# Cross-attention and router on unscaled rows, with the norm's factor applied to the scores and the logits

## The chip, the cores and the metric

The kernel runs on one core of one Trainium2 chip. The metric is the device time of one launch in microseconds, the median of several runs. Three runs of the kernel before took 2564.76 us (2563.63 to 2566.18).

## The reference, cut to what matters

One layer of an encoder trunk for 2048 rows of 1024 numbers, all in float32: a gated short convolution, a cross-attention into 256 memory rows (4 heads), and an expert-choice mixture of 16 experts. Each of the last two reads rows that are divided by their own root mean square.

```python
def rms_norm(x, g):
    y = xf * lax.rsqrt(jnp.mean(xf * xf, axis=-1, keepdims=True) + RMS_EPS)
    return (y * g.astype(jnp.float32)).astype(x.dtype)

# in memory_cross_attention(xn, memn, ...), xn = rms_norm(h, norm_xattn)
scores = jnp.einsum('bshd,bmhd->bhsm', q, k).astype(jnp.float32) * XATTN_HEAD_DIM ** -0.5
p = jax.nn.softmax(scores, axis=-1).astype(v.dtype)
# in expert_choice_moe(xn, router, ...), xn = rms_norm(h, norm_ffn)
probs = jax.nn.softmax((xn @ router).astype(jnp.float32), axis=-1)
aff, idx = lax.top_k(jnp.swapaxes(probs, 1, 2), cap)
xe = xn[bidx, idx]
```

The factor `rsqrt(mean(x*x)+eps)` is one number per row, so scores and logits are linear in it: multiplying the row by it, or the row's scores and logits, gives the same values up to rounding.

## The kernel before

Every product is made of three TensorE passes on halves of float32 numbers: a number is split into a high part (`_hi`, written by ScalarE) and the rest (`_lo`, written by VectorE), and `product` issues hi*hi, hi*lo and lo*hi (lines 197 to 199). Weights come in strips of 1 MB (`w_raw`, four slots), which ScalarE (L85) and VectorE (L90) split into `w_hi` and `w_lo` (three slots each). The program has two blocks, `front` and `back`; `front` ends and `back` begins with a barrier of all five engines. Each engine has its own instruction list, and a hand-written order of semaphore waits ties the lists together.

`front` has three stages. First the memory rows are turned into the two tables `query_by_keys` and `values_by_output`; early in it ScalarE's DMA queue loads small vectors (the norm gains, the convolution taps, the router). Then `conv_tile` runs over four tiles of 512 rows. Then `attend_tile(i, n, last)` runs over the same four tiles; tiles alternate between the buffers `h` and `vin` (`tiles[n]`), two in a hardware loop and two written out. The last stage is the one that the change touches. In one of its tiles:

- PE turns the tile's normalised rows (`turn_rows`, L1090: 32 transposes of 128x128 from `xn` into PSUM, 8 blocks of columns). ScalarE copies them out times the gain (`turned_hi`, L581, into `act_hi`), VectorE writes the rest (`turned_lo`, L835, into `act_lo`). From these PE makes the scores.
- VectorE takes each row's maximum (`row_max`, L871), ScalarE the exponentials (L605), VectorE scales them (L883), PE turns them (L1137) and multiplies by `values_by_output`. `add_half` (L812) adds the result to the tile in two halves of 512 columns, two instructions each.
- ScalarE squares and sums the rows (`half_squares`, L563), `rms` computes the factor `rstd` on VectorE (L817, L818, L203 to L207) with ScalarE's square root in between (L568). VectorE writes the rows times factor and gain to `xn` (L918), POOL stores the sum (L423, `residual`) and these rows (L426, `normed_rows`), and PE turns the rows again (L1090) for the router: ScalarE writes `q_hi` (L639), VectorE `q_lo` (L927).
- PE meanwhile makes the convolution's output product for the next tile, which `add_half` adds to that tile's x. Then come the router's 24 matmuls with 16 outputs, the copy of the logits to SBUF (L647), four small transposes (L1174), and VectorE's read of them (`read_logits`, L863) with a softmax over 16 experts (L943 to L950).
- At the end of a tile the same norm is computed for the next tile: squares, `rms`, then `scale_rows` (three blocks of rows on VectorE, L828, the fourth on ScalarE, L574) into `xn`, on which the next tile's `turn_rows` waits.

The last tile has no next one: there PE has nothing between its last attention product and the router. POOL's part of a tile is the two stores, then a wait until both have landed (`stored`, L428), also in the last tile. `xn` shares its memory with the exponentials `pr`; `rows_free` says that the store of `xn` has landed. SP loads the strips in order, and after strip 3 of a tile the next tile's convolution values (L357), which overwrite `tiles[1 - n]`.

Of the kernel before, what the change touches and what calls it, by code (L numbers as in the profile page):

```python
# [26 lines left out]
ALU = mybir.AluOpType  # L27
# [107 lines left out]
def build(nc, x, mem, norm_mix, norm_xattn, norm_mem, norm_ffn, norm_final, conv_w_in, conv_w, conv_w_out,  # L135
# [27 lines left out]
    gains = sb("gains", [P, 3, KB])  # L163
# [7 lines left out]
    stat = sb("stat", [P, 68])  # L171
# [38 lines left out]
    def front():  # L210
# [54 lines left out]
        at_squares, at_var, at_root, at_chain, at_rstd = (  # L265
            sem("at_squares"), sem("at_var"), sem("at_root"), sem("at_chain"), sem("at_rstd"))
        rows_vector, rows_scalar = sem("rows_vector"), sem("rows_scalar")
# [18 lines left out]
        ss_b = stat[:, 64:68]  # L286
        r_tmp = r_buf[:, :]
# [5 lines left out]
        BODY_CHAIN = 6 + 6 + 4 + 5  # L293
# [15 lines left out]
        with nc.Block() as block:  # L309
            @block.sync  # L310
            def _(sp):
# [38 lines left out]
                def attend_tile(i, n, last):  # L350
                    for s in range(8 if last else NS):
# [16 lines left out]
            def _(pool):  # L368

                pool.sem_inc(v_free, 1)  # L370
                pool.sem_inc(r_free, 1)
                pool.memset(ones[:, :], 1.0).then_inc(const_step, 1)
# [47 lines left out]
                def attend_tile(i, n, last):  # L420
# [3 lines left out]
                    pool.wait_ge(rows_vector, i * (2 * TB - 1) + (2 * TB - 1))  # L424
# [15 lines left out]
            def _(act):  # L440
# [79 lines left out]
                act.wait_ge(consts_loaded, 6 * STEP)  # L520
# [49 lines left out]
                def scale_rows(n, i):  # L570

                    act.wait_ge(at_rstd, i + 1)
                    t = TB - 1
                    act.activation(xn[:, t, :], tiles[n][:, t, :], ACT.Copy,  # L574
                                   scale=rstd[:, t:t + 1]).then_inc(rows_scalar, 1)

# [13 lines left out]
                scale_rows(0, 0)  # L590
# [3 lines left out]
                def attend_tile(i, n, last):  # L594
# [20 lines left out]
                    split(4)  # L615
                    exponents(0)
# [30 lines left out]
                    act.activation(logits_t, bank(1 if last else 0, 0)[0:E, :], ACT.Copy).then_inc(logits_out, 1)  # L647
# [10 lines left out]
            def _(dve):  # L658
# [156 lines left out]
                def rms(chain, count, number):  # L815
# [5 lines left out]

                def scale_rows(n, before_last=None):

                    dve.sem_inc(at_rstd, 1)
                    for t in range(TB - 1):
                        if t == 2 and before_last is not None:
                            before_last()
                        dve.tensor_scalar(xn[:, t, :], tiles[n][:, t, :], rstd[:, t:t + 1], None, ALU.mult).then_inc(  # L828
                            rows_vector, 1)
# [16 lines left out]
                rms(Chain(dve, at_chain), 2 * TB, 1)  # L846
                scale_rows(0)
# [909 lines left out]
```

## Time and profile before

| | |
|---|---|
| median of three runs | 2564.76 us |
| the profiled execution | 2557.83 us, of which its span is 2556.1 us |
| PE, DVE, ACT, POOL busy | 93%, 53%, 40%, 7% of the span |
| attention stage | about 725 to 1304 us of the span |
| granted clock of TensorE, mean | 0.963 |

A time in a row is microseconds from the start of the span. A busy PE says nothing of idle places of a few microseconds, so the stage has to be read in order of time. In a row of the timeline, the bracket at the end gives how long the engine stood idle before it and whose work ended that.

### The profile page before, as it was taken

How to read it: one execution, taken by the hardware profiler on the slowest of the kernel's cores; microseconds unless marked ns; L12 is line 12 of the kernel's file. 1: busy time of each engine (PE TensorE's matmuls, PEld its weight loads, DVE VectorE, ACT ScalarE, POOL GpSimd, SP SyncE). 2: the span in 40 equal slices, each digit the busy share in tenths (PEclk: the TensorE clock that was granted, in tenths of full speed). 3: DMA queues.
4: the chain of work that ended last, by engine and by line, in shares of the span. 5: the costliest groups of instructions: out<-in, count | busy, mean ns of one | idle time of the engine just before them, and what ended most of it. 6: DMA issues, size and time to landing. Idle time of an engine off the chain costs nothing. (4 is left out here: it accounts for less than half of the span.)

```text
span 2556.1 us, 29750 instructions
## 1 busy us (share of the span) xinstructions
PE 2366.9 (93%) x11942; PEld 2000.3 (78%) x11943; DVE 1365.0 (53%) x1605; ACT 1022.0 (40%) x1191; POOL 170.7 (7%) x143
## 2 busy tenths in 40 slices
PE   7999999999989999999933999999999999999991
PEld 7878888887778788787823888888888888888881
DVE  5344434444344555454365666666666666666564
ACT  4532322222143443444321545444545454454452
POOL 0000000000000000000001011111111111100101
PEclk9999999999999999999965999999999999999995
DMA  7642434343323417142032566666666666666657
GB/s 256 252 161 99 148 116 144 103 148 127 134 87 131 165 51 263 67 185 96 1 140 83 174 218 214 218 214 215 218 214 216 220 211 202 204 214 214 215 189 263
DMA packets 266128, 433.70 MB, mean 170 GB/s; under 512 B 15088, under 2 KB 146192, under 8 KB 266048
## 3 DMA queue, kind: packets, MB, share of 16 engines
q1 hardware_dynamic: 240064, 362.37, 41.3%
q0 software_dynamic: 18560, 69.58, 9.0%
q10 hardware_dynamic: 7424, 0.61, 0.3%
q8 instruction: 59, 0.97, 0.2%
q14 instruction: 21, 0.17, 0.0%
HBM read 372.62 MB, written 59.92 MB: 169 GB/s over the span
## 5 line engine op out<-in xcount | busy, mean ns | idle before, releaser
L90 DVE TENSOR_TENSOR w_lo<-w_raw,w_hi 128x2048 fp32r<-128x2048 f32 x300 | 687.4, 2292 | 661.1 <-ACT w_hi L85 659.5
L85 ACT ACTIVATE w_hi<-w_raw 128x2048 fp32r<-128x2048 f32 x300 | 574.4, 1915 | 696.1 <-PE ps L199 598.9
L1701 PE MATMUL ps<-act_hi,w_hi 128*128 128x512 f32 x1024 | 359.2, 395 | 4.6 <-DVE act_hi L1562 2.7
L1701 PE MATMUL ps<-act_lo,w_hi 128*128 128x512 f32 x1024 | 360.4, 398 | 2.3 <-DVE xs L1605 2.3
L197 PE MATMUL ps<-w_hi,q_hi 128*128 128x512 f32 x800 | 314.2, 393 | 3.5 <-DVE vin L1575 1.4
L199 PE MATMUL ps<-w_hi,q_lo 128*128 128x512 f32 x800 | 311.8, 390 | 0.0
L198 PE MATMUL ps<-w_lo,q_hi 128*128 128x512 f32 x800 | 311.7, 390 | 0.0
L1702 PE MATMUL ps<-act_hi,w_lo 128*128 128x256 f32 x1024 | 287.9, 281 | 0.0
L1702 PE MATMUL ps<-act_lo,w_lo 128*128 128x256 f32 x1024 | 286.5, 280 | 0.0
L1701 PEld LDWEIGHTS ps<-act_lo,w_hi 128*128 128x128 f32 x1024 | 192.5, 188 | 51.9 <-issue 5.0
L1701 PEld LDWEIGHTS ps<-act_hi,w_hi 128*128 128x128 f32 x1024 | 192.7, 188 | 51.0 <-issue 7.3
L197 PE MATMUL ps<-w_hi,act_hi 128*128 128x512 f32 x512 | 201.1, 393 | 2.6 <-DVEq L774 2.6
L199 PE MATMUL ps<-w_hi,act_lo 128*128 128x512 f32 x512 | 200.3, 391 | 0.0
L198 PE MATMUL ps<-w_lo,act_hi 128*128 128x512 f32 x512 | 200.2, 391 | 0.0
L197 PE MATMUL ps<-act_hi,w_hi 128*128 128x512 f32 (+1 forms) x512 | 188.4, 368 | 12.7 <-DVE act_lo L677 6.3
L1702 PEld LDWEIGHTS ps<-act_hi,w_lo 128*128 128x128 f32 x1024 | 194.9, 190 | 0.0
L1702 PEld LDWEIGHTS ps<-act_lo,w_lo 128*128 128x128 f32 x1024 | 193.4, 189 | 0.0
L199 PE MATMUL ps<-act_hi,w_lo 128*128 128x512 f32 (+1 forms) x512 | 187.7, 367 | 0.0
L198 PE MATMUL ps<-act_lo,w_hi 128*128 128x512 f32 (+1 forms) x512 | 187.6, 366 | 0.0
L197 PEld LDWEIGHTS ps<-w_hi,q_hi 128*128 128x128 f32 x800 | 150.2, 188 | 36.8 <-DVE vin L1575 1.7
L199 PEld LDWEIGHTS ps<-w_hi,q_lo 128*128 128x128 f32 x800 | 150.3, 188 | 31.3
L198 PEld LDWEIGHTS ps<-w_lo,q_hi 128*128 128x128 f32 x800 | 150.4, 188 | 30.3
(238 smaller groups left out, 3033.1 us busy)
## 6 DMA issues: line engine op xcount, KB each, us to landing
w_raw<-in_moe_w_gate SPq DMA_DIRECT2D x64, 1024.0 KB, 4.8
w_raw<-in_moe_w_up SPq DMA_DIRECT2D x64, 1024.0 KB, 4.8
w_raw<-in_moe_w_down SPq DMA_DIRECT2D x64, 1024.0 KB, 5.0
w_raw<-in_conv_w_in SPq DMA_DIRECT2D x48, 1024.0 KB, 5.1
w_raw<-in_conv_w_out SPq DMA_DIRECT2D x16, 1024.0 KB, 11.4
w_raw<-query_by_keys SPq DMA_DIRECT2D x16, 1024.0 KB, 6.3
w_raw<-values_by_output SPq DMA_DIRECT2D x16, 1024.0 KB, 4.9
h<-in_x SPq DMA_DIRECT2D x6, 2048.0 KB, 10.1
```

The source lines that it names most:

```text
L85: act.activation(self.hi[split], self.raw[raw], ACT.Copy).then_inc(self.hi_done, 1)
L90: dve.tensor_tensor(self.lo[split], self.raw[raw], self.hi[split].bitcast(F32), ALU.subtract).then_inc(self.lo_vector, 1)
L197: pe.matmul(o, lhs[0], rhs[0], start=first, stop=False)
L198: pe.matmul(o, lhs[0], rhs[1], start=False, stop=False)
L199: return pe.matmul(o, lhs[1], rhs[0], start=False, stop=last)
L1701: pe.matmul(o, hi[:, k, c], xt[n][:, k, :], start=k == 0, stop=False)
L1702: last = pe.matmul(o[:, 0:CAP], lo[:, k, c], xt[n][:, k, 0:CAP], start=False, stop=k == KB - 1)
```

## The change

- `turn_rows` reads `tiles[n]` itself and not `xn`. The transposes at a tile's start wait for `add_half` alone. `scale_rows` is gone from both engines, with the semaphores `at_rstd` and `rows_scalar`.
- The scores are unscaled. `row_max` has a small VectorE multiply behind each of its four reductions, and the exponentials take `rstd` as their scale.
- The factor for the router gets its own place, `rstd3`. The rows for the router take the gain `norm_ffn` in the copies out of PSUM (L639 and L927 before), and `read_logits` multiplies by `rstd3`. One more small load, the gain by columns, stands in ScalarE's DMA queue.
- `rows_free` is now waited for by ScalarE ahead of the exponentials. SP waits for the tile's first 8 blocks of transposes before it loads the convolution values.
- In the last tile the first half of the router's transposes comes as soon as the first half of the columns is added. The row's factor is computed after the router's halves are written, and the rows to be stored (`norm_rows`) come after the softmax.

```diff
@@ SP, attend_tile
                         if s == 3 and not last:
                             sp.wait_ge(tile_free, i + 1)
+                            sp.wait_ge(turned, i * 24 + KB)
                             sp.dma_start(v_tiles[1 - n], ...).then_inc(v_loaded, STEP)
@@ POOL, attend_tile
-                    pool.wait_ge(rows_vector, i * (2 * TB - 1) + (2 * TB - 1))
+                    pool.wait_ge(rows_vector, i * TB + TB)
@@ ACT
-                for n, gain in enumerate((norm_mix, norm_xattn)):
+                for n, gain in ((0, norm_mix), (1, norm_xattn), (3, norm_ffn)):
                     act.dma_start(gains[:, n, :], gain[0].rearrange("(k p) -> p k", p=P),
...
-                scale_rows(0, 0)
                 turned_hi(0)
...
                                     act.activation(pr[:, hd, t, :], scores_bank(half, t)[:, hh, :], ACT.Exp,
-                                                   bias=neg_max[:, hd, t:t + 1],
+                                                   bias=neg_max[:, hd, t:t + 1], scale=rstd[:, t:t + 1],
...
+                    act.wait_ge(rows_free, i + 1)
                     exponents(0)
...
-                    half_squares(n, 1, i * 4 + 4)
-                    take_root(i * 2 + 2)
-                    if last:
-                        prime(act, primer, 3, ACT.Exp)
+                    if not last:
+                        half_squares(n, 1, i * 4 + 4)
+                        take_root(i * 2 + 2)
                     for k in range(KB):
                         act.wait_ge(turned, i * 24 + (2 * KB + k + 1))
-                        act.activation(q_hi[:, k, :], bank(1 - k // 4, k % 4), ACT.Copy).then_inc(n3_hi, 1)
+                        act.activation(q_hi[:, k, :], bank(k // 4 if last else 1 - k // 4, k % 4), ACT.Copy,
+                                       scale=gains[:, 3, k:k + 1]).then_inc(n3_hi, 1)
+                    if last:
+                        half_squares(n, 1, i * 4 + 4)
+                        take_root(i * 2 + 2)
+                        prime(act, primer, 3, ACT.Exp)
...
                     if not last:
-                        act.wait_ge(rows_free, i + 1)
-                        scale_rows(1 - n, i + 1)
                         turned_hi(i + 1)
@@ DVE
-                rms(Chain(dve, at_chain), 2 * TB, 1)
-                scale_rows(0)
+                rms(Chain(dve, at_chain), 2 * TB, 1, rstd)
                 turned_lo(0)
...
+                            dve.tensor_tensor(part, part, rstd[:, 2 * j:2 * j + 2].unsqueeze(1).to_broadcast([P, 2, 2]),
+                                              ALU.mult).then_inc(maxed, 1)
...
-                        dve.wait_ge(rows_free, i + 1)
-                        scale_rows(1 - n, read_logits)
+                        read_logits()
                         turned_lo(i + 1)
                     else:
+                        rms(chain, i * 16 + 16, i * 2 + 2, rstd3)
                         read_logits()
...
                     dve.sem_inc(probs_done, 1)
+                    if last:
+                        norm_rows()
@@ PE, attend_tile
-                    pe.wait_ge(rows_vector, i * (2 * TB - 1) + (TB - 1))
-                    pe.wait_ge(rows_scalar, i + 1)
-                    turn_rows(0, 0)
+                    pe.wait_ge(added, i * 8 + 2)
+                    turn_rows(n, 0, 0)
                     pe.wait_ge(added, i * 8 + 4)
                     pe.wait_ge(logits_read, i + 1)
-                    turn_rows(1, 1)
+                    turn_rows(n, 1, 1)
...
+                    if last:
+                        pe.wait_ge(added, i * 8 + 6)
+                        turn_rows(n, 0, 0)
+                        pe.wait_ge(added, i * 8 + 8)
+                        turn_rows(n, 1, 1)
```

PE, between the first and the second tile of the stage, before. The L1174 rows are the transposes of the logits, the L197 row is the first product of the next tile's scores.

```order
L1174 MATMUL ps<-ident,junk 128x16 [waits logits_out,at_added]
L1174 MATMUL ps<-ident,junk 128x16 x3
L1090 MATMUL ps<-ident,xs 128x128 [waits rows_scalar,rows_vector]
L1090 MATMUL ps<-ident,xs 128x128 x15
L1090 MATMUL ps<-ident,xs 128x128 [waits logits_read,at_added]
L1090 MATMUL ps<-ident,xs 128x128 x15
L197 MATMUL ps<-w_hi,act_hi 128x512 [waits n1_lo,front_strip_lo_vector]
```

The same place now:

```order
L1176 MATMUL ps<-ident,junk 128x16 [waits logits_out,at_added]
L1176 MATMUL ps<-ident,junk 128x16 x3
L1091 MATMUL ps<-ident,vin 128x128 [waits at_added]
L1091 MATMUL ps<-ident,vin 128x128 x15
L1091 MATMUL ps<-ident,vin 128x128 [waits logits_read,at_added]
L1091 MATMUL ps<-ident,vin 128x128 x15
L197 MATMUL ps<-w_hi,act_hi 128x512 [waits n1_lo,front_strip_lo_vector]
```

The order on PE is the same; the transposes read the tile (`vin`) and have lost their waits for the scaled rows.

VectorE (DVE), from the last step of the factor to the end of `front` in the last tile, before. The L927 row writes the router's low parts, L863 reads the logits, L943 to L950 are the softmax, L918 the rows for the store.

```order
L207 TENSOR_TENSOR stat<-stat 128x4 [waits at_chain]
L918 SCALAR_TENSOR_TENSOR xs<-vin,stat,gain_row 128x1024 [waits at_chain]
L918 SCALAR_TENSOR_TENSOR xs<-vin,stat,gain_row 128x1024 x3
L927 TENSOR_TENSOR q_lo<-ps,q_hi 128x512 [waits n3_hi] x8
L863 COPY r_buf<-ps 128x64 [waits r_free,logits_turned]
L943 TENSOR_REDUCE stat<-r_buf 128x4 [waits logits_read]
L944 TENSOR_TENSOR r_buf<-r_buf,stat 128x64 [waits at_chain]
L947 TENSOR_REDUCE stat<-r_buf 128x4 [waits r_exp]
L948 RECIPROCAL stat<-stat 128x4 [waits at_chain]
L949 TENSOR_TENSOR r_buf<-r_buf,stat 128x64 [waits at_chain]
L950 COPY probs<-r_buf 128x64 [waits at_chain]
L309 UNCONDITIONAL_BRANCH [waits at_chain]
```

The end of the same list now, from the last step of the factor on:

```order
L207 TENSOR_TENSOR stat<-stat 128x4 [waits at_chain]
L851 TENSOR_TENSOR r_buf<-ps,stat 128x64 [waits r_free,logits_turned,at_chain]
L942 TENSOR_REDUCE stat<-r_buf 128x4 [waits logits_read]
L943 TENSOR_TENSOR r_buf<-r_buf,stat 128x64 [waits at_chain]
L946 TENSOR_REDUCE stat<-r_buf 128x4 [waits r_exp]
L947 RECIPROCAL stat<-stat 128x4 [waits at_chain]
L948 TENSOR_TENSOR r_buf<-r_buf,stat 128x64 [waits at_chain]
L949 COPY probs<-r_buf 128x64 [waits at_chain]
L911 SCALAR_TENSOR_TENSOR xs<-vin,stat,gain_row 128x1024 [waits at_chain]
L911 SCALAR_TENSOR_TENSOR xs<-vin,stat,gain_row 128x1024 x3
L310 UNCONDITIONAL_BRANCH
```

The four row instructions of 1024 columns went from ahead of the router's low parts to the very end; the low parts now stand ahead of the factor.

ScalarE's (ACT) DMA queue early in `front`, now:

```order
L462 DMA gains<-in_norm_mix 128x8x1
L462 DMA gains<-in_norm_xattn 128x8x1
L462 DMA gains<-in_norm_ffn 128x8x1
L465 DMA taps<-in_conv_w 128x8x1 x3
L467 DMA gain_row<-in_norm_ffn 128x1024
```

The third row is new; before, the queue went from `in_norm_xattn` to the three taps.

## Rows read from the trace of the kernel before

**Rows 1.** The waits of PE, 780 to 1310 us: total, times, longest.

```profile
PE ps L1090 <- DVE xs L918: 10.6, 1, 10.6
PE ps L1090 <- DVE xs L828: 3.7, 3, 1.2
```

**Rows 2.** Timeline, PE at the first attention tile: start, duration.

```profile
732.59 6.57 PE L1090 MATMUL ps<-ident,xs 128*128 128x128 f32 x32 [7.79 <-DVE xs L828]
738.91 0.48 PE L197 MATMUL ps<-w_hi,act_hi 128*128 128x512 f32 x1
```

**Rows 3.** Timeline, DVE and ACT at the same place.

```profile
724.84 2.36 DVE L812 TENSOR_TENSOR h<-ps,h 128x1024 f32<-128x1024 f32 x2 [6.58 <-PE ps L199]
...
730.14 0.16 DVE L207 TENSOR_TENSOR stat<-stat 128x4 f32<-128x4 f32 x1
```

**Rows 4.** Timeline, PE at the second and third attention tile.

```profile
885.37 5.30 PE L1090 MATMUL ps<-ident,xs 128*128 128x128 f32 x32 [1.25 <-DVE xs L828]
...
1035.25 0.39 PE L1174 MATMUL ps<-ident,junk 16*128 16x16 f32 x4 [0.77 <-ACT junk L647]
1036.88 3.71 PE L1090 MATMUL ps<-ident,xs 128*128 128x128 f32 x32 [1.25 <-DVE xs L828]
```

**Rows 5.** Timeline, DVE at the third tile: eight low parts.

```profile
1038.30 5.36 DVE L835 SCALAR_TENSOR_TENSOR act_lo<-ps,gains,act_hi 128x512 fp32r<-128x512 f32 x8 [1.47 <-ACT act_hi L581]
```

**Rows 6.** Timeline, PE from the last attention product into `back`.

```profile
1292.16 4.99 PE L1090 MATMUL ps<-ident,xs 128*128 128x128 f32 x32 [10.55 <-DVE xs L918]
1296.90 0.48 PE L197 MATMUL ps<-q_hi,r_hi 128*16 128x512 f32 x1
...
1306.86 0.45 PE L1650 MATMUL ps<-ident,probs 128*128 128x128 f32 x1 [3.06 <-PEq L309]
```

**Rows 7.** Timeline, DVE in the same stretch.

```profile
1281.64 2.35 DVE L812 TENSOR_TENSOR vin<-ps,vin 128x1024 f32<-128x1024 f32 x2 [19.40 <-PE ps L199]
...
1287.14 4.87 DVE L918 SCALAR_TENSOR_TENSOR xs<-vin,stat,gain_row 128x1024 f32<-128x1024 f32 x4
...
1305.63 0.20 DVE L950 COPY probs<-r_buf 128x64 f32<-128x64 f32 x1
```

**Rows 8.** Timeline, ACT in the same stretch.

```profile
1282.90 0.63 ACT L563 ACTIVATE junk<-vin 128x512 uint8<-128x512 f32 x1 [19.20 <-DVE vin L812]
...
1287.40 0.20 ACT L119 ACTIVATE primer<-primer 128x1 f32<-128x1 f32 x1
1293.28 0.60 ACT L639 ACTIVATE q_hi<-ps 128x512 fp32r<-128x512 f32 x1 [5.67 <-PE ps L1090]
...
1302.75 0.59 ACT L647 ACTIVATE junk<-ps 16x512 f32<-16x512 f32 x1 [4.72 <-PE ps L199]
```

**Rows 9.** Timeline, POOL's last row store, and SP's last store.

```profile
1292.58 0.74 POOL L426 DMA_DIRECT2D normed_rows<-xs  x1 [7.27 <-DVE xs L918]
...
1305.91 0.36 SPq L364 DMA_DIRECT2D normed_rows<-r_buf  x1
```

**Rows 10.** Issue to landing: the last row store (L426), the last sum store (L423).

```profile
DMA to landing us min/median/max: 8.8/8.8/8.8
...
DMA to landing us min/median/max: 7.0/7.0/7.0
```

**Rows 11.** By line, ScalarE's DMA queue: issue time ns min/median/max, first and last start.

```profile
L462 ACTq DMA_DIRECT2D taps<-in_conv_w x3: 3187/4133/8087, 16.3 to 28.6; - x3
L465 ACTq DMA_DIRECT2D r_raw<-in_moe_router x1: 1359/1359/1359, 32.4 to 32.4; - x1
```

**Rows 12.** Timeline, strip 3 of the first stage: split on DVE, first use on PE.

```profile
35.86 2.29 DVE L90 TENSOR_TENSOR w_lo<-w_raw,w_hi 128x2048 fp32r<-128x2048 f32 x1 [13.49 <-ACT w_hi L85]
...
40.11 0.28 PE L197 MATMUL ps<-act_hi,w_hi 128*128 128x256 f32 x1
```

**Rows 13.** Timeline, second attention tile: strip 4 asked for by SP, split by ACT.

```profile
861.47 0.36 SPq L77 DMA_DIRECT2D w_raw<-values_by_output  x1
912.56 1.92 ACT L85 ACTIVATE w_hi<-w_raw 128x2048 fp32r<-128x2048 f32 x1 [8.96 <-PE ps L199]
```

More of the change, by code:

```diff
@@ L286, in front @@
         ss_b = stat[:, 64:68]
+        rstd3 = stat[:, 68:72]
         r_tmp = r_buf[:, :]
@@ L813, in add_half, with rms @@
                                           ALU.add).then_inc(added, 1)
-                def rms(chain, count, number):
+                def rms(chain, count, number, rstd):
                     dve.wait_ge(at_squares, count)
@@ L820, in rms @@
                     refine_rstd(dve, chain, rstd, root, var, tmp, tmp2)
[L822 to L829, printed above, removed]
                 def turned_lo(i):
@@ L862, in read_logits @@
                         dve.wait_ge(r_free, i + 1)
-                        dve.tensor_copy(r_tmp, bank(0 if last else 1, 0)[:, 0:TB * E]).then_inc(logits_read, 1)
+                        dve.tensor_tensor(rt, bank(1, 0)[:, 0:TB * E].rearrange("p (t e) -> p t e", e=E),
+                                          rstd3.unsqueeze(2).to_broadcast([P, TB, E]), ALU.mult).then_inc(
+                                              logits_read, 1)
                     def row_max(half):
@@ L914, in attend_tile, with norm_rows @@
                     add_half(n, 1)
-                    rms(chain, i * 16 + 16, i * 2 + 2)
-                    split(10)
-                    for t in range(TB):
-                        dve.scalar_tensor_tensor(xn[:, t, :], tiles[n][:, t, :], rstd[:, t:t + 1], gain_row[:, :],
-                                                 ALU.mult, ALU.mult).then_inc(rows_vector, 1)
-                    split(11)
+                    def norm_rows():
+                        for t in range(TB):
+                            dve.scalar_tensor_tensor(xn[:, t, :], tiles[n][:, t, :], rstd3[:, t:t + 1], gain_row[:, :],
+                                                     ALU.mult, ALU.mult).then_inc(rows_vector, 1)
+                    if not last:
+                        rms(chain, i * 16 + 16, i * 2 + 2, rstd3)
+                        split(10)
+                        norm_rows()
+                        split(11)
                     if not last:
@@ L933, in attend_tile @@
                         add_half(1 - n, 1)
-                        rms(chain, i * 16 + 24, i * 2 + 3)
-                        dve.wait_ge(rows_free, i + 1)
-                        scale_rows(1 - n, read_logits)
+                        rms(chain, i * 16 + 24, i * 2 + 3, rstd)
+                        read_logits()
                         turned_lo(i + 1)
@@ L939, in attend_tile @@
                     else:
+                        rms(chain, i * 16 + 16, i * 2 + 2, rstd3)
                         read_logits()
@@ L1081, in _, with turn_rows @@
                 tiles_loop(pe, conv_tile)
-                def turn_rows(half, group, wait_bank=None):
+                def turn_rows(n, half, group, wait_bank=None):
                     for k in range(4 * half, 4 * half + 4):
@@ L1150, in attend_tile @@
                         rows_out(base, first + 8, (act_hi, act_lo), 0, lambda kk: pe.wait_ge(v_lo_done, i * KB + (KB + kk + 1)))
-                    pe.wait_ge(added, i * 8 + 8)
-                    pe.wait_ge(rows_vector, i * (2 * TB - 1) + (2 * TB - 1))
-                    turn_rows(0, 1)
-                    turn_rows(1, 0, None if last else lambda k: pe.wait_ge(added, i * 8 + (9 + k // 2)))
-                    if not last:
+                    if last:
[3 more added lines that the diff above has]
+                        turn_rows(n, 1, 1)
+                    else:
+                        pe.wait_ge(added, i * 8 + 8)
+                        turn_rows(n, 0, 1)
+                        turn_rows(n, 1, 0, lambda k: pe.wait_ge(added, i * 8 + (9 + k // 2)))
                         rows_out(base, first + 10, (act_hi, act_lo), 1, lambda t: pe.wait_ge(n3_lo, i * KB + (t + 1)))
-                    g = 1 if last else 0
                     if not last:
```

41 lines of the change are left out of this document (20 added, 21 removed).

## The prediction

> **What bounds the kernel now.** The page says that PE is busy for 93% of the span, so a gain can only come from a place where PE stands still. I read the list of PE's waits over the attention stage first. It names two waits for row scaling: 10.6 us once on L918, and 3.7 us in three pieces on L828 [rows 1]. The first tile's wait lies ahead of that window, and the timeline gives it as 7.8 us [rows 2]. These five places hold 7.8 + 3.7 + 10.6 = 22.1 us, and all are waits of `turn_rows` for rows times their factor. The list has no wait of the probability transposes (L1137), so the scores and exponentials between two such places are hidden, and PE runs through each tile without a gap that matters. Second, I followed VectorE and ScalarE through each place to see which step ends last once the scaling is gone.
>
> **The first tile.** PE's last product ends at 724.8 (732.59 less 7.79) [rows 2]. The first half of the tile was added long before, so 16 transposes run at once; half of the full-speed 3.71 us for 32 [rows 4] is 1.86 us. The other 16 wait for the second half of the add, which ends at 724.84 + 2.36 = 727.2 [rows 3], and are done at about 729.1. But the factor is still in the way: both engines work in order, ScalarE's square root stands ahead of `turned_hi` and VectorE's `rms` ahead of `turned_lo`. VectorE is free at 730.14 + 0.16 = 730.3 [rows 3]; one low part takes 5.36 / 8 = 0.67 us [rows 5], with handing over about 0.9. So the first product starts at 731.2 where it started at 738.91 [rows 2]: **7.7 us gained**. Later blocks come every 0.67 us, as fast as PE takes them.
>
> **The three tile changes inside the stage.** PE waited 1.25 us behind the logits' transposes [rows 4]. Now the transposes follow at once; `read_logits` on VectorE has their 1.86 us of cover before the second half needs it. VectorE's first low part is ready while PE still transposes. The 1.25 us goes three times: **3.75 us**. At the second tile the 32 transposes took 5.30 us, against 3.71 at the third [rows 4]; the granted clock, at full speed before, had fallen to the lower level (1.2 of 2.4 GHz) for them. With a shorter pause I take it as not falling: **1.6 us**. The bounds of this term are 0 and 1.6.
>
> TensorE: Matmul & The Clock Gate of the Trainium skill (Part 1) says that the gate follows how busy PE has lately been and that the point of the change varies from run to run. By it, the 2 us pause that stays at the first tile could bring the clock down there; the sum would then be worse by the 1.6 us above.
>
> **The last tile.** Up to the probabilities it gets faster. The first 16 transposes hide under `add_half`. This ends at 1281.64 + 2.35 = 1284.0 [rows 7]; the other 16 end at 1286.0. The router's products took 1302.75 - 1296.90 = 5.85 us [rows 6, 8], so they end at 1291.8. VectorE's eight low parts (now with a gain, as in [rows 5]) are written from 1284.0 to 1289.4, ahead of them. ScalarE's high parts, about 0.6 us each [rows 8], end at 1287.2. Squares, root and table load, which took 1287.60 - 1282.90 = 4.7 us [rows 8], follow and end at 1291.9. The logits copy then starts at about 1291.95. From there to the end of the softmax before were 1305.83 - 1302.75 = 3.08 us [rows 7, 8]: 1295.05, 10.8 us sooner.
>
> But the four row instructions now come after that: 4.87 us [rows 7], to 1299.95. POOL followed them by 1292.58 - 1292.01 = 0.57 us [rows 7, 9], so the row store is issued at 1300.5. POOL waits in the last tile too for its landing, before it reaches the barrier that lets `back` begin. The landing took 8.8 us [rows 10]: 1309.3. Before, that landing (1301.4) was covered by the router and the softmax, and the last to arrive was SP with its small store, at 1305.91 + 0.36 = 1306.27; PE went on at 1306.86 [rows 6, 9]. With the same 0.6 us `back` begins at 1309.9: **3.0 us lost**. The sum store landed in 7.0 us [rows 10], which would give 1.2 us lost. I take 8.8, since it is the same store and nothing else was moved then.
>
> DMA: Bandwidth & Descriptors of the Trainium skill (Anatomy of one DMA) puts a DMA at about 2.0 us plus its bytes at 436 GB/s. For 2 MB that is an estimated 6.8 us, a loss of 1.0 and not 3.0 us; the measured landing decides here.
>
> **What costs nothing.** Four reductions per tile get a multiply of 0.16 us (like L207 [rows 3]) and the exponentials a second per-row operand. Both lie ahead of L1137, which does not wait; were that cover gone, four times 0.2 us a tile would cost 3 us. With the gain, a low part of the router takes 0.67 us [rows 5], eight of them 5.4 us; in the first three tiles they lie under PE's product for the next tile, in the last they are counted. SP's new wait holds strip 4 back: before it was asked for at 861.47 and used by ScalarE at 912.56 [rows 13]; now it is asked for at about 886, behind a 2 MB load. That leaves 26 us for both.
>
> The new gain load lies in ScalarE's DMA queue, in which issuing blocks ScalarE. The three taps, of as many pieces, took 8.1, 4.1 and 3.2 us, ever less as the large loads end, and the router, also 1024 pieces, 1.36 us [rows 11]. The queue's end moves by the price of its late places, so I take 1.36. Strip 3 is ready at 35.86 + 2.29 = 38.15 and first used at 40.11 [rows 12], 1.96 us of slack: **no cost**. At 3.2, 4.1 or 8.1 us the price is 1.2, 2.2 or 6.1 us.
>
> **Sum.** -7.7 - 3.75 - 1.6 + 3.0 = -10.05 us. The profiled execution (2557.83 us, of which 2556.1 is the span) would become 2547.8. It lies 6.9 us under the median; I carry the difference over to the median, 2564.76 - 10.1 = **2554.7 us**. Every place keeps its shift, as PE never waits for a load between them.
>
> **The rivals.**
> - The last store does not hold `back`, as the barrier might not need POOL. For it: before, the barrier was never seen to wait for POOL. Against: POOL's `stored` wait stands before the branch. Then `back` begins after VectorE's 1299.95 + 0.6 = 1300.6, a gain of 6.3 in place of the loss: 2545.4 us. Chance 9%.
> - The new load in ScalarE's queue outruns its slack. For it: the three taps, each over the 1.96 us. Against: the router's row. The price is 1.2 to 6.1 us: 2556 to 2561 us. Chance 13%.
> - Clock. It falls in the pause that stays at the first tile, and the fall at the second stays too: 3.2 us less, 2557.9 us. For it: one of the three like pauses did it. Chance 11%.
> - The change does not do what it says: the factor's chain stays on the way. For the first tile I have counted this (731.2, not 729.1); if the low parts wait for more, 1 to 2 us go, inside the range.
> - Slower than before: SP's wait. In three tiles (those with a next one) the convolution values and strip 4 start together after the transposes. If strip 4 is not in SBUF 26 us later, ScalarE, VectorE and PE wait. It must come 5 us too late in each of three tiles to use up 10 us and add 5: then 2570 us. Against: 2 MB loads and strips land in about 10 us. Chance 4%.
>
> **The numbers.** The forecast itself, 2552 to 2557, has 60%; 3% stays for what I do not see. A range of 2551 to 2560.5 holds the forecast, the clock case and nearly all of the queue case, and leaves out the barrier case and the slow one. About 0.2% (5.1 us) is what a measurement of this kernel can tell from no change. Faster by more, that is under 2559.6: 0.89; within it, from the upper end of the queue case and the unseen: 0.07; slower: 0.04.
>
> **What would show it.** In the new profile PE's first score product should start 6 to 7 us after the end of the convolution's last one. No pause of over 1 us should stand behind the logits' transposes at the next three tiles. In the last tile the softmax should end some 11 us sooner after the last attention product, POOL's row store should follow it by 5.5 us, and the first instruction of `back` should come 3 us later than now, counted from the last product, with VectorE idle for some 9 us ahead of it. If `back` starts right after the row instructions, the barrier step is wrong. If PE stands still before strip 3 of the first stage, the queue step is wrong. If PE waits for `w_lo` in the middle of a tile, SP's wait is no cheap one.

## The result, and the profile after

On the chip of the first comparison the median fell from 2565.4 us (2563.6 to 2566.2) to **2545.4 us** (2543.6 to 2547.1); the ratio is 0.9923, 95% interval 0.9911 to 0.9936. That is 20 us, twice the forecast's 10, and below its range. The two profiled executions differ by less: the spans are 2556.1 and 2544.3 us, 11.8 apart. So there are two questions: whether the stages moved as forecast, and where the other 8 us come from.

The list of PE's waits, 780 to 1310 us, answers to [rows 1]:

```profile
PE ps L1652 <- PEq L310: 17.7, 1, 17.7
...
PE ps L1176 <- ACT junk L647: 3.0, 4, 0.8
PE ps L197 <- DVE q_lo L883: 0.8, 4, 0.2
PE ps L1091 <- DVE vin L810: 0.7, 1, 0.7
```

Both waits of `turn_rows` for scaled rows are gone. In their place stands one long wait, behind the last tile: L1652 is the first instruction of `back`. PE's timeline at the first tile, the second, the third and the last (with [rows 2, 4, 6]):

```profile
723.82 1.91 PE L1091 MATMUL ps<-ident,h 128*128 128x128 f32 x16
726.43 1.97 PE L1091 MATMUL ps<-ident,h 128*128 128x128 f32 x16 [0.70 <-DVE h L810]
730.41 0.65 PE L197 MATMUL ps<-w_hi,act_hi 128*128 128x512 f32 x1 [2.02 <-DVE act_lo L824]
...
877.08 3.71 PE L1091 MATMUL ps<-ident,vin 128*128 128x128 f32 x32
...
1025.29 0.39 PE L1176 MATMUL ps<-ident,junk 16*128 16x16 f32 x4 [0.77 <-ACT junk L647]
1025.61 3.71 PE L1091 MATMUL ps<-ident,h 128*128 128x128 f32 x32
...
1268.77 1.91 PE L1091 MATMUL ps<-ident,vin 128*128 128x128 f32 x16
...
1297.70 0.66 PE L1652 MATMUL ps<-ident,probs 128*128 128x128 f32 x2 [17.67 <-PEq L310]
```

The first score product starts at 730.41 and not at 738.91. At the tile changes the transposes follow the logits with no pause. But the product at 730.41 lasts 0.65 us where it lasted 0.48. The granted clock is still 1.00 during the transposes and the pause of 2.02 us behind them, and falls to the lower level as the products start. In windows over that place the columns are length, PE busy, granted clock, DMA share and GB/s:

```profile
725.00:728.00 3.00, 2.30 (x21) 1.00 0.00 0
728.00:730.40 2.40, 0.39 (x4) 1.00 0.30 38
730.40:733.00 2.60, 2.59 (x7) 0.53 0.97 333
733.00:736.00 3.00, 3.00 (x13) 0.84 1.04 378
```

VectorE in the last tile, with [rows 7]:

```profile
1268.97 2.36 DVE L810 TENSOR_TENSOR vin<-ps,vin 128x1024 f32<-128x1024 f32 x2 [19.41 <-PE ps L199]
1271.24 5.35 DVE L925 SCALAR_TENSOR_TENSOR q_lo<-ps,gains,q_hi 128x512 fp32r<-128x512 f32 x8
...
1281.91 0.20 DVE L949 COPY probs<-r_buf 128x64 f32<-128x64 f32 x1
1282.27 4.87 DVE L911 SCALAR_TENSOR_TENSOR xs<-vin,stat,gain_row 128x1024 f32<-128x1024 f32 x4 [0.16 <-DVE probs L949]
1297.69 0.06 DVE L1488 MEMSET ints<- 128x1 uint32 x1 [10.55 <-PEq L310]
```

POOL there, with [rows 9]:

```profile
1287.71 0.74 POOL L429 DMA_DIRECT2D normed_rows<-xs  x1 [15.07 <-DVE xs L911]
```

The softmax ends 13.1 us after the last addition began (1282.11 - 1268.97), where it took 24.2. VectorE then writes the scaled rows and stands idle for 10.55 us, and `back` begins 28.73 us after that addition, not 25.22. The store at 1287.71 landed 7.0 us after its issue:

```profile
DMA to landing us min/median/max: 7.0/7.0/7.0
```

That is 1294.7, and PE's first instruction of `back` comes 3.0 us later.

So at the start of `back` the changed kernel is 9.16 us ahead (1306.86 - 1297.70); the forecast's sum was 10.05. The spans differ by 2.6 us more, and that part lies in `back`, which the change does not touch. The medians differ by 11 us more than the starts of `back`; most of those runs have no trace.

### The profile page after: what moved, and what is told of

Its sections match the earlier page's. It is cut to its first block and busy times, and to the rows that moved or that the text cites. A ratio compares the mean times of both kernels' runs of the same rounds, so it can differ in the third digit from the quotient of the medians.

```text
span 2544.3 us, 29746 instructions
## 1 busy us (share of the span) xinstructions
PE 2359.2 (93%) x11943; PEld 1989.9 (78%) x11943; DVE 1360.8 (53%) x1609; ACT 1025.3 (40%) x1187; POOL 170.1 (7%) x143
## 5 line engine op out<-in xcount | busy, mean ns | idle before, releaser
L197 PE MATMUL ps<-w_hi,q_hi 128*128 128x512 f32 x800 | 313.8, 392 | 3.5 <-DVE vin L1577 1.4
L197 PE MATMUL ps<-w_hi,act_hi 128*128 128x512 f32 x512 | 201.7, 394 | 4.6 <-DVEq L772 2.6
L197 PE MATMUL ps<-act_hi,w_hi 128*128 128x512 f32 (+1 forms) x512 | 187.9, 367 | 13.0 <-DVE act_lo L675 6.6
L197 PEld LDWEIGHTS ps<-w_hi,q_hi 128*128 128x128 f32 x800 | 150.1, 188 | 37.0 <-issue 1.8
```

What stands on the lines that cost most here:

```text
L197: pe.matmul(o, lhs[0], rhs[0], start=first, stop=False)
```

## Experiments

**The two kernels again, unchanged.**

> The kernel before, unchanged. The profiled execution that the forecast rested on took 2557.8 us, its four other runs 2563.6 to 2566.2. Theory A (the profiled execution was a lucky one: the time comes out in steps, by the pace at which TensorE restarts in the experts, and most runs have more experts in the slow pace): the runs here are about 2565 again, and single ones fall near 2558; a longer run shows more experts of 69.4 us between the first transposes of one and the next, against 68.56 for the quick ones, and each such expert adds 0.84 us, with the stages ahead of the experts within 1 us of each other. Rival B (the difference lies ahead of the experts, in start and clock): the experts take 68.56 us alike and the start of the last part shifts by the whole difference. Rival C (taking a profile makes this kernel faster): all profiled executions are near 2558, all others near 2565.

> The changed kernel, unchanged, next to the kernel before on the same chip. The edit's own work, read from the two traces, is 9.2 us up to the start of the selection of tokens; the rest of the 20 us of the medians lies behind it. Theory A (pace of the restarts): 2544 to 2547 again, with one or two experts of 69.4 us, and the part behind the attention stage about 1246.6 us against the kernel before's 1249 to 1256. Rival B: that part takes the same in both kernels within 1 us, and the ratio's surplus lies in the stages ahead. If the first time was chance, the difference of the medians here comes down to about 10 us.

On this second chip the kernel before took 2555.6 us (2552.6 to 2563.9, 23 runs) and the changed one 2550.2 (2546.9 to 2551.8, 9 runs): ratio 0.9977, interval 0.9967 to 0.9987. The 20 us had become 5. Theory A had the first kernel at about 2565 and the second at 2544 to 2547, and missed both. Rival C fell: this time the profiled execution of the kernel before, 2560.4, was slower than the median of its own set, 2554.3. Rival B fell too: `back` began 1.3 us sooner than in the first trace (1305.59), not later.

Most of `back` is the 16 experts, one after the other. For each, PE transposes its tokens (L1686), multiplies them by the gate and up weights (L1701, L1702), and then makes the down products. PE's first transposes of consecutive experts, in the second trace of the kernel before:

```profile
1720.05 1.91 PE L1686 MATMUL ps<-ident,vin 128*128 128x128 f32 x16
1789.48 1.91 PE L1686 MATMUL ps<-ident,h 128*128 128x128 f32 x16
...
1996.01 1.91 PE L1686 MATMUL ps<-ident,vin 128*128 128x128 f32 x16
2064.58 1.91 PE L1686 MATMUL ps<-ident,h 128*128 128x128 f32 x16
2134.02 1.91 PE L1686 MATMUL ps<-ident,vin 128*128 128x128 f32 x16
```

The distances are 69.43 us between the first two, then 68.57 and 69.44. There is nothing between 68.7 and 69.3 in any trace of a kernel that waits ahead of the gate products as these do. (The very first distance, 52 to 54 us in every trace, is left out here; 14 are left.) Inside an expert PE runs 128 pairs of gate and up products (512 columns with the high part, 256 with the low). Here are the first, the second and the last gate product of an expert of the long kind, and then of one of the short kind, in the same trace:

```profile
1466.45 0.49 PE L1701 MATMUL ps<-act_lo,w_hi 128*128 128x512 f32 x1 [0.29 <-DVE xs L1605]
...
1466.90 0.40 PE L1701 MATMUL ps<-act_lo,w_hi 128*128 128x512 f32 x1
...
1511.42 0.40 PE L1701 MATMUL ps<-act_lo,w_hi 128*128 128x512 f32 x1
...
1883.00 0.49 PE L1701 MATMUL ps<-act_lo,w_hi 128*128 128x512 f32 x1 [0.29 <-DVE xs L1605]
...
1883.44 0.40 PE L1701 MATMUL ps<-act_lo,w_hi 128*128 128x512 f32 x1
...
1927.13 0.39 PE L1701 MATMUL ps<-act_lo,w_hi 128*128 128x512 f32 x1
```

From the second product to the last are 126 pairs: 44.52 us, or 0.3533 us a pair, in the long expert, and 43.69 us, or 0.3467, in the short one. 128 x 0.0066 = 0.85 us, the difference of the distances. The granted clock is 1.00 in both and the order is the same. Of the 14 distances, nine are long (69.3 or more) in this trace, five in the first trace of the kernel before, one in the first of the changed kernel and four in its second.

**The last store and the order in the last tile.** First, POOL no longer waits in the last tile for its row store:

```diff
-  pool.dma_start(row_v..., xn).then_inc(stored, STEP)
-  pool.wait_ge(stored, i * 3 * STEP + 2 * STEP)
+  pool.dma_start(row_v..., xn).then_inc(last_rows if last else stored, STEP)
+  pool.wait_ge(stored, i * 3 * STEP + (STEP if last else 2 * STEP))
...
+  pool.wait_ge(last_rows, STEP)      # back, ahead of the first use of the rows
+  dve.wait_ge(last_rows, STEP)       # back, ahead of the first write over xs
```

> The changed kernel, with the last tile's store of normalized rows taken out of what the end of the attention stage waits for: its landing is waited for by GpSimd ahead of the first use of the stored rows, and by VectorE ahead of its first write over the rows' buffer. Nothing is left out. Theory (the stage's end is held by that store since the change): the two matmuls that open the next part start 8 to 9 us after the last addition less late, at about 1289.5 us in the place of 1297.7, and the kernel is about 8 us faster than the changed one, near 2537. Rival (the stage's end has waited for something else, the drain of the queues or the router's softmax and its 3 us behind it): less than 1 us.

Measured: 2548.6 us (2546.2 to 2552.0), 1.6 below the changed kernel beside it, not 8, and the runs of the two overlap. Its trace (POOL):

```profile
1285.79 0.74 POOL L430 DMA_DIRECT2D normed_rows<-xs  x1 [15.07 <-DVE xs L913]
1294.89 1.03 POOL L1362 DMA_DIRECT2D primed<-normed_rows  x2 [8.36 <-POOLq L311]
```

That trace has SP's first strip of `back` go out at 1294.42, 8.6 us after that store was issued; with the wait it is 10.0 (1297.67 - 1287.71). So POOL's wait is worth 1.3 us. No engine waits there for the store in the code, and `back` still begins only after the 2 MB have landed. The landing comes 7.0 us after the issue, at 1292.8, and PE starts 1.6 us behind it. The DMA engines have nothing else to move (columns: length, granted clock, DMA share, GB/s):

```profile
1292.00:1293.00 1.00, 0.50 0.26 98
1293.00:1294.40 1.40, 0.50 0.00 0
```

What in the block's end waits for the landing no trace names. Second, the last tile gets its old order back, with the router still on raw rows (VectorE's part of the edit, cut):

```diff
   # ScalarE, VectorE and their order in the last tile as in the other tiles
-  if not last:
-      rms(chain, i * 16 + 16, i * 2 + 2, rstd3)
-      split(10)
-      norm_rows()
-      split(11)
+  rms(chain, i * 16 + 16, i * 2 + 2, rstd3)
+  split(10)
+  norm_rows()
+  split(11)
```

> The changed kernel, but in the last tile the squares, the root, the factor and the scaled rows with their store come ahead of the router's low parts again, as in the kernel before; the router still takes raw rows. Theory (the last tile's row store, issued 18.7 us after the second addition began instead of 10.9, gave back what the raw rows gained): the store lands about 8 us sooner, the router's softmax ends later instead, about 23 us after that addition, and the next part starts 24 to 25 us after it in the place of 28.7: about 4 us faster than the changed kernel, near 2541.5. Rival (the order costs nothing, as the softmax is as long as before): 0 within 1 us. A third reading, that TensorE's share of the last tile stays the bound: no gain either, and the softmax ends 24 us after the addition.

Measured: 2543.1 us (2542.1 to 2543.9), 7.1 below the changed kernel on the same chip; ratio to the kernel before 0.9951 (0.9937 to 0.9964). POOL and SP in its trace:

```profile
1280.39 0.74 POOL L429 DMA_DIRECT2D normed_rows<-xs  x1 [7.27 <-DVE xs L908]
...
1291.01 0.36 SPq L366 DMA_DIRECT2D normed_rows<-r_buf  x1
1291.93 0.37 SPq L77 DMA_DIRECT2D w_raw<-in_moe_w_gate  x1
```

The store is issued 10.9 us after the last addition began (1269.45) and its landing is covered; the softmax and SP's small store behind it are the last to end, and `back` starts 22.5 us after the addition, where the forecast of this run had 24 to 25 and the changed kernel 28.7. The new order in the last tile costs 6.2 us.

**The pause ahead of the gate products.** PE's only wait in the experts, over 14 of them, in the second trace of the kernel before:

```profile
PE ps L1701 <- DVE xs L1605: 4.0, 14, 0.3
```

```diff
-  pe.wait_ge(freed, e * NF + f + 1)
+  if f:
+      pe.wait_ge(freed, e * NF + f + 1)
...
+  if has_next:                         # at the expert's end
+      pe.wait_ge(freed, e * NF + NF)
```

and for the longer pause `max(f, 1) + 1` in the place of `f + 1`.

> The kernel before, with one wait of TensorE relaxed: ahead of an expert's first gate products it waits until VectorE has split the turned tokens (long done there), and no longer for VectorE's first half of the scaled output, which reads other banks. In the trace of the kernel before, TensorE stands still there 0.29 us in each of 14 experts, its only wait in the experts, and every expert runs all its 128 pairs of gate and up products at one of two paces, 0.347 or 0.353 us a pair. Theory (the pace is picked when TensorE restarts behind that wait): without the pause all experts take the same time, about 68.2 us, the time is 4 us (14 x 0.29) shorter than that of a kernel before with only quick experts, near 2547, and its runs lie within 2 us of each other. Rival 1 (the pace comes from elsewhere, as from the loads or the splits): experts of both lengths remain, the gain is 4 us and the spread of 5 to 10 us stays. Rival 2: the pause only moves to the next wait, no gain.

> The kernel before, with the same wait made longer: TensorE waits ahead of an expert's first gate products until VectorE has written both halves of the scaled output (one more increment), which by the trace ends about 1.9 us after TensorE's last down product, in the place of 0.7. Nothing else changes. Theory (any restart picks one of the paces): 15 pauses longer by about 1.3 us each, 19 us in all if each adds its length, so near 2573, and experts of two lengths 0.86 us apart are still there. Rival (the short pause of 0.29 us itself puts the engine out of step, and a real stop brings it to one pace): experts of one length only.

> The changed kernel with the same wait relaxed. Theory: with the pace of the experts the same in both kernels, the difference to the kernel before with the relaxed wait is that of the stages ahead alone, 9 to 10 us (the forecast's sum was 10.05, the start of the selection stood 9.16 earlier in the first pair of traces and 7.83 in the second), so about 2538. Rival (the change itself shifts the experts' pace): a difference of 15 to 20 us as in the first medians, or of 5 as in the second.

> The changed kernel, its last tile in the old order (squares, root, scaled rows and their store ahead of the router's low parts), with the same wait relaxed. Expected 6 us below the changed kernel with the relaxed wait: the selection starts 22.5 us after the last addition began in the place of 28.7, as the trace of the kernel with the old order showed. Near 2532, the fastest of all. Rival (the 7 us between the medians of the two were pace): a difference of 1 to 3 us.

The wait was gone, and all experts came out alike, but at the slower pace. So the theory's gains did not come: 2547, 2538 and 2532 us were forecast for the three relaxed kernels, and each took 10 to 11 us more. Of the kernel before without the pause:

```profile
1580.57 1.91 PE L1686 MATMUL ps<-ident,vin 128*128 128x128 f32 x16
1649.43 1.91 PE L1686 MATMUL ps<-ident,h 128*128 128x128 f32 x16
1718.27 1.91 PE L1686 MATMUL ps<-ident,vin 128*128 128x128 f32 x16
...
1924.85 1.91 PE L1686 MATMUL ps<-ident,h 128*128 128x128 f32 x16
1993.70 1.91 PE L1686 MATMUL ps<-ident,vin 128*128 128x128 f32 x16
```

There are fourteen distances of 68.83 to 68.88 in each of the three kernels, and 0.3533 us a pair in every expert but the first, which starts behind a wait of 2.6 us. In these kernels and all the others, the quick pace appears only behind a stop. The long pause gave a mixture again (69.9 and 70.8 us, five long ones) and 2578.0 us, beside 2558.0 for the unchanged kernel: the 0.29 us had become 1.6 (22.4 us in 14 waits), 18.4 us in all.

With the experts alike, the two kernels compare as follows: 2557.0 us (2553.9 to 2559.0) before and **2548.3 us** (2546.7 to 2549.4) after, 8.7 us by medians (the ratios to the unchanged kernel before on that chip are 0.9998, interval 0.9989 to 1.0007, and 0.9967, 0.9954 to 0.9979), 9.8 by spans (2554.8 and 2545.0) and 9.79 at the start of `back`. Nothing is won or lost behind that. The third kernel, with the old order in the last tile, took 2543.0 us (2540.6 to 2543.4), 14.0 below the first. But the runs of the kernel before without the pause still spread over 5.1 us, where the theory had 2: the pace of the experts is not all that varies from run to run.

**What picks the pace.**

```diff
+  if s == 0 and m == 0:
+      pe.matmul(o[:, 0:64], hi[:, 0, c], xt[n][:, 0, 0:64], start=True, stop=True)
```

> The kernel with raw rows, the last tile in the old order and no pause ahead of an expert's gate products, with one product more in each expert: 64 columns, written into the bank that the first gate product then overwrites. Without a pause all experts ran the pairs at 0.3532 us. Theory (each stream has two steady paces, and what comes right ahead of it, a stop or another instruction, picks one): all experts of one length again, and, if 64 columns are enough to change the step, 0.3472 us a pair and 68.0 us an expert, which is 0.83 us less in each of 16 and about 13 us in all, near 2530. Rival (only a real stop can change the pace): 0.3532 us in every expert, time up by 16 x 0.05, no gain.

> The same with a product of 256 columns in the place of 64. Theory as before; the two widths tell whether the step depends on the length of what goes ahead. If the quick pace comes: about 2531, since the added product costs 16 x 0.11 = 1.8 us. Rival: 0.3532 us a pair in every expert and 2 us more than without the product.

Both rivals held: 0.3533 us a pair in every expert but the first with either width, and 2544.4 and 2545.4 us. Another instruction ahead does not bring the quick pace. Then a stop that nobody else releases, at the expert's end:

```diff
   pe.wait_ge(freed, e * NF + NF)
+  strips.done(pe, e * NS, NS - 1)     # PE's own last down product
```

> The kernel with raw rows, the last tile in the old order and the relaxed wait, in which TensorE now stops ahead of an expert's first gate products until its own last down product has ended; it waits for nobody else. Theory (a stop lets the stream start at the quick pace, and which pace comes depends on the moment of the release): the moment is now the same in every expert, so all experts run at one pace. If the quick one: 0.3472 us a pair, 0.78 us less an expert than at 0.3532, less some 0.2 to 0.4 us for the stop, 6 to 9 us in all, near 2536. If the slow one: 2546. Rival (the pace is chance at each stop): experts of two lengths 0.8 us apart, near 2540.

> The same stop behind TensorE's own last product in the kernel before. If the pace follows from the stop alone it is the one that the other kernel with this stop shows, and the two kernels differ by their stages ahead alone, 14 us (2557.0 less 2543.0 with the relaxed wait and no stop). Rival: the two kernels show different shares of quick experts, so the pace follows from what lies far ahead.

Neither reading held as it stood. The added wait gave mostly the slow pace (experts 1 to 13 all slow in the one kernel, ten of 13 in the other), and the quick one in experts 14 and 15 of both, which under the old wait were slow in 18 of 20 cases. Nor was the stop the same in every expert, as the forecast had it: in experts 1 to 13 PE stood still for 0.26 and for 0.62 to 0.70 us in turn, and the three quick ones among them came behind stops of 0.64 and 0.65 us. So the kind of stop and the place in the program go with the pace, and what decides it was not found. The times were 2548.1 and 2561.2 us: no gain, and the two differ by 13.1, near the 14 expected.

**ScalarE's queue.**

```diff
-  for n, gain in enumerate((norm_mix, norm_xattn)):
+  for n, gain in ((0, norm_mix), (1, norm_xattn), (3, norm_ffn)):
```

> The kernel before with one part of the change alone: the third gain vector is loaded into a fourth slot by ScalarE's queue, ahead of the taps, and ScalarE waits for seven loads. Forecast's step (cost 0, 1.4 of 1.96 us of slack used): ScalarE's split of the fourth strip, at 33.91 in the kernel before, starts 0.5 to 1.5 us later, TensorE still starts on that strip without a stall at about 40.1, and the conv stage's first product stays within 0.6 us of 132.4. Rival (the load fills the queue and costs its share of the 15.5 us that the three tap loads took, 5 us): the split starts at 39, TensorE stalls 3 us on that strip, and the conv stage starts 3 us later.

> The kernel before with three such loads in the place of one, two of them into spare slots that nobody reads. If each further load costs 2 to 2.7 us in ScalarE's queue (8.06 us for three such loads in the changed kernel's trace): the split of the fourth strip starts near 38.5 to 39.5, TensorE stalls on it 2.5 to 4 us, and the conv stage starts as much later. This bounds the slack that the forecast leaned on. Rival (the queue's time is one fixed stretch that does not grow with the loads): split at 34 to 35 and no stall.

ScalarE's timeline with one more load:

```profile
16.62 7.99 ACTq L459 DMA_DIRECT2D gains<-in_norm_ffn  x1
...
24.64 9.37 ACTq L462 DMA_DIRECT2D taps<-in_conv_w  x3
...
35.23 1.91 ACT L85 ACTIVATE w_hi<-w_raw 128x2048 fp32r<-128x2048 f32 x1 [15.11 <-PE ps L199]
```

and with three more:

```profile
16.41 8.03 ACTq L459 DMA_DIRECT2D gains<-in_norm_ffn  x1
...
24.46 7.40 ACTq L459 DMA_DIRECT2D gains<-in_norm_ffn  x2
31.89 2.79 ACTq L462 DMA_DIRECT2D taps<-in_conv_w  x3
...
36.01 1.92 ACT L85 ACTIVATE w_hi<-w_raw 128x2048 fp32r<-128x2048 f32 x1 [16.11 <-PE ps L199]
```

Whichever load is third waits 8 us. Those behind it took 9.4 us together where there were four (in the kernel before), 10.5 with five and 11.5 with seven. The first further load moves the split by 1.0 us (35.23 - 33.91, less 0.3 us of later start), three by 2.0. PE has no new wait in either, one execution of each. Neither forecast for three loads held (38.5 to 39.5, or 34 to 35 us; it was 36.01); the second comes nearer, and the prediction's step, no cost, stands.

**The even comparison, a third time.**

> The kernel before, unchanged, once more, beside the next one on the same chip. If the pace of each expert is drawn anew at each stop: runs from 2552 (few slow experts) to 2566 (all fourteen slow), which is the spread from chip to chip and run to run so far, and the trace's count of slow experts says where in it its own time lies, at 0.86 us each.

> The changed kernel, unchanged, once more. With the pace drawn anew, its difference from the kernel before is 9 us with 3 us to either side by the draw: -6 to -12 us. If the change itself favoured the quick pace, as the first medians (-20 us) would have it, the trace shows no more than two slow experts again and the difference is near 20 us. Theory: the first; the second chip gave -5.

Kernel before 2561.5 us (2553.8 to 2563.7, 23 runs), changed kernel 2546.5 (2545.5 to 2549.9, 5 runs): ratio 0.9945 (0.9932 to 0.9958), 14.7 us by its own runs (2561.2). This is outside the 6 to 12 us of the theory and short of the 20. The trace of the changed kernel has two long distances, as the rival wanted, so that the rival is not out. The four pairs of traces, in us (the changed kernel less the one before):

| pair | start of `back` | long distances of 14 | from the start of the 14 distances to PE's last product | spans |
|---|---|---|---|---|
| first | -9.16 | 5 and 1 | -3.1 | -11.8 |
| second | -7.83 | 9 and 4 | -4.5 | -13.1 |
| third | -9.68 | 6 and 2 | -3.5 | -13.8 |
| without the pause | -9.79 | all alike | -0.2 | -9.8 |

## Why the forecast was right and wrong

**The failed step is the last one: carrying the 6.9 us between the profiled execution and the median over to the changed kernel.** The difference was no constant. In three sets of runs of the kernel before, the profiled execution lay 7.5 us under the median, 6.1 above it and 0.2 above it; in three sets of the changed kernel it lay 0.6 above, 2.9 under and 1.0 above. Of the 9.3 us between the forecast 2554.7 and the measured 2545.4, 7.5 are this step (-6.9 carried over, +0.6 found), and 1.8 lie between the sum, 10.05, and the difference of the two profiled executions, 11.86. The forecast took no width for the step, and so its range was too narrow by its largest term.

Why the medians of the first comparison lie 20 us apart is not shown. A part of the spread comes from work that the change does not touch, in which an expert takes 68.56 or 69.42 us. The first trace of the kernel before had five long distances, and its other runs were 6 to 8 us slower; nine more long ones would be 9 x 0.86 = 7.7 us. But those runs have no trace, and that would be all 14 long, where no trace of that kernel has more than nine. The stages ahead vary too: PE's first transposes of the second expert began at 1444.2, 1442.4 and 1446.3 us in the three traces of the unchanged kernel, 4.0 us apart.

By its own steps, in the first pair of traces:
- **First tile, 7.7 us.** The product starts 8.5 us earlier, but 0.8 us of it is an earlier end of the convolution (PE's last product ended at 723.98 and not at 724.80). From that end it is 6.4 us to the first score product, where it was 14.1: 7.7. Right.
- **Clock.** The rival with 11% happened in half. The clock fell right behind the pause that stays at the first tile and cost 1.6 us: from that tile's first transposes to those for its router PE took 121.1 us, against 119.5 in the two traces in which it did not fall. It fell in eight of the ten traces of kernels with the raw rows. TensorE: Matmul & The Clock Gate of the Trainium skill (Part 1) has the point of the change vary from run to run, and the traces agree: the pause was 2.02 us in all ten. The other half, the fall at the second tile, was gone as forecast (3.71 us for 32 transposes), and so it was in all ten. In each of the eight traces with scaled rows the clock fell once at a tile change, in six of them at the second tile.
- **Tile changes, 3.75 and 1.6 us.** The lead at the logits' transposes grew by 2.99 us from the second tile to the third (2.85 forecast) and by 1.41 from the third to the fourth (1.25). Right.
- **Last tile, +3.0 us.** The softmax gained 11.1 us (10.8 forecast), the row store was issued 18.7 us after the addition began (18.9 forecast), and the stage ended 3.5 us later. The size is right by two errors that cancel: the landing took 7.0 us and not 8.8, and from the landing to `back` it was 3.0 us and not 0.6. The sum has the store's landing as what `back` waits for, and that held; POOL's wait for it is only 1.3 us of the delay, for without it `back` still began after the landing. The rival "does not hold `back`" (2545.4 us) has the number of the median, and not its reason; that is luck.
- **ScalarE's queue and SP's wait, 0.** Both right. ScalarE's split of the first stage's strip came at 34.36 us and not at 33.91, with no new wait of PE. In the second tile SP asked for strip 4 at 881.27 (886 forecast), and PE's list of waits has none for a strip.

Sum at the start of `back`: 9.16 us, against 10.05; the missing 0.9 us is the fallen clock (1.6) and the last tile (0.5), less the earlier start (0.8) and 0.3 us more at the tile changes. With the experts held alike the whole change is 8.7 us by medians and 9.8 by spans.

**What stays open.** In all three pairs with the pause the changed kernel had fewer long experts. Over all kernels with the old wait and the old stages ahead it was 26 of 70, with raw rows 18 of 70, which may be chance. Why whole sets of runs on a chip sit high or low is not settled either. So the size in one comparison (5, 15 or 20 us) says little. The sign is safe: the intervals of the ratio lie below 1 in all three.

**A better version.** Raw rows with the last tile in the old order beat both: 2543.1 us beside 2550.2 for the changed kernel and 2555.6 for the one before on the same chip.

## What to carry to other kernels

Before adding a gain to a median, find out why the profiled execution differs from it; if the same instructions take two lengths in one trace, some of that difference may be a draw, and then it belongs into the range. Compare two versions with that source held still: here, with one relaxed wait, medians, spans and the start of `back` gave 8.7, 9.8 and 9.8 us. A term that comes out right should be read apart all the same; the last tile's 3 us were two errors of opposite sign. And an order that ends a stage's result sooner is worth only what its last store allows: here `back` began 1.6 us after a store's landing for which no instruction waited.

## What the hardware showed unasked

- The stream of 512-column and 256-column products has two steady paces at the same granted clock (1.00), 0.3467 and 0.3533 us a pair. The pace is there from the start of an expert's stream and held for 45 us. Without a stop ahead only the slower one came; stops of 0.29 or 1.6 us gave both; PE's wait for its own last product gave mostly the slower.
- With a 2 MB store in GpSimd's queue as the last work of a block, the next block began 8.6 us after its issue and 1.6 us after its landing, although nothing in the code waited for it.
- That store landed in 7.0 us in the traces with raw rows, and in 7.9 to 8.8 us in the eight with scaled rows. Why is open.
- In ScalarE's queue the third small load takes 8 us. With one and with three more of them the queue's split of the fourth strip came 1.0 and 2.0 us later.
- Behind 32 transposes and a pause of 2.0 us the clock fell in eight traces of ten, with the same work ahead of it. In the changed kernel with the relaxed wait it stayed up:

```profile
728.00:730.40 2.40, 0.41 (x4) 1.00 0.29 44
730.40:733.00 2.60, 2.57 (x11) 1.00 0.97 319
```
